# The mixer's wide projections as 512-column products over half the contraction

### What is the reference?

```python
z = x @ w_in
q_g, k_g, v_g, a_lr, r_g, q_r, k_r, v_r, g_r = jnp.split(z, _split_points(MIX_SPLITS), axis=-1)
log_a = jax.nn.log_sigmoid((a_lr @ w_gate_up + b_gate).astype(jnp.float32)) / GLA_TAU
...
qr = rotary(heads(q_r, RET_HEADS), pos)
kr = rotary(heads(k_r, RET_HEADS), pos) * (RET_DK ** -0.5)
...
y = jnp.concatenate([o_g.reshape(bsz, t_len, GLA_V), o_r.reshape(bsz, t_len, RET_V)], axis=-1) @ w_out
```

### What does the change do?

Of the wide projections, a unit now holds 512 columns over half of the contraction. A piece is 12 matmuls of 512 columns, and two of them, one for each half, fill a bank together; the engines that empty a bank do so once for both. A wide projection needs both of its units from its first chunk on. The order of the pieces, the places of the tree's steps and of the splits in the list, and the buffers that the later units go to change with it. One late raw buffer of the three still waits for all pieces, two only for the last piece that reads the first half of the input. k_g and q_g stay as they were.

```diff
-MIX = [("k_g", 0), ("q_g", 0), ("q_r", 0), ("q_r", 1), ("v_g", 0), ("k_r", 0), ("v_g", 1), ("k_r", 1),
-       ("r_g", 0), ("v_r", 0), ("r_g", 1), ("g_r", 0), ("g_r", 1), ("v_r", 1)]
+MIX = [("k_g", 0), ("q_g", 0), ("q_r", 0), ("q_r", 1), ("v_g", 0), ("v_g", 1), ("k_r", 0), ("k_r", 1),
+       ("r_g", 0), ("r_g", 1), ("v_r", 0), ("v_r", 1), ("g_r", 0), ("g_r", 1)]
+NARROW = ("k_g", "q_g")
...
+RAW_ORDER = (2, 3, 0, 1, 6, 8, 4, 7, 5)
+HI_FIRST, HI_ORDER = (4, 2, 3, 0, 1), (4, 2, 3, 0, 5, 6, 1)
...
+    for name, c in [("v_g", 0), ("v_g", 1), ("k_r", 0), ("v_g", 2), ("k_r", 1), ("v_g", 3), ("k_r", 2), ("k_r", 3)]:
+        order += chunk(name, c)
+    order += window("r_g") + chunk("v_r", 0) + window("g_r")
+    for c in range(1, NC):
+        order += chunk("v_r", c)
...
-        ("v_g", 0, 0): [("turn_kq",), ("split", 7), ("tree_diff",)],
+        ("v_g", 0, 0): [("turn_kq",), ("split", 8), ("tree_diff",)],
...
-    tree_at = order.index(("k_r", 0, 2))
-    for n in range(2 * NC):
-        after.setdefault(order[tree_at + n], []).insert(0, ("tree", n))
+    tree_at = order.index(("v_g", 1, 2))
+    for n, at in enumerate((0, 1, 2, 4, 5, 6, 8, 10)):
+        after.setdefault(order[tree_at + at], []).insert(0, ("tree", n))
...
-            elif n >= U_FFN[0] and slots is RAW_SLOT:
-                e.wait_ge(piece_done, len(pieces))
-            elif n >= U_FFN[0]:
+            elif slots is RAW_SLOT and slots[n] >= RING:
+                e.wait_ge(piece_done, len(pieces) if slots[n] == RING + 1 else first_half_used)
+            elif slots is HI_SLOT and n >= U_FFN[0]:
...
+            def half_piece(b, j, un, c0, n_rows):
+
+                wait_split(e, un)
+                if b >= PROJ and not j:
+                    e.wait_ge(piece_free[b % PROJ], b // PROJ)
+                wh, wl = parts(un, XK)
+                c = slice(c0 % XHALF, c0 % XHALF + n_rows)
+                for k in range(XK):
+                    kk = XK * j + k
+                    mm = products(ps[0:n_rows, b % PROJ, :], xp_hi[:, c0 // XHALF, kk, c], xp_lo[:, c0 // XHALF, kk, c], wh[:, k, :], wl[:, k, :],
+                                  kk == 0, kk == KD - 1)
+                mm.then_inc(piece_done, 1)
...
-                s = slice(256 * j, 256 * j + 256)
-                dst = kr_tok[:, c, s]
-                link(rotate(dst, piece_no[("pre", name, j, c, un)], P, c))
+                p = ("pre", name, j, c, un)
+                for i in range(2):
+                    link(rotate(kr_tok[:, c, 256 * i:256 * i + 256], piece_no[p], place[p], i, P, c))
```

More of the change, by code:

```diff
@@ L100 @@
 PLAIN = {ffn_out_units(l)[i] for l in range(DEPTH) for i in PLAIN_GROUPS}
[L103 to L108, removed]
 def unit_before(slots, n):
@@ L118, in turn_of, with hi_slot @@
     return sum(slots[m] == slots[n] for m in slots if m <= n)
-RAW_SLOT = slots_of(RING, RING_LATE, 2, list(range(N_UNITS)))
-HI_SLOT = slots_of(HI, HI_LATE, HI, [n for n in range(N_UNITS) if n not in PLAIN])
+RAW_ORDER = (2, 3, 0, 1, 6, 8, 4, 7, 5)
+HI_FIRST, HI_ORDER = (4, 2, 3, 0, 1), (4, 2, 3, 0, 5, 6, 1)
+def hi_slot(m):
+    m -= N_MIX
+    return (m + N_MIX) % HI if m < 0 else HI_FIRST[m] if m < HI else HI_ORDER[(m - HI) % HI_LATE]
+RAW_SLOT = {n: n % RING if n < N_MIX else RAW_ORDER[(n - N_MIX) % RING_LATE] for n in range(N_UNITS)}
+HI_SLOT = {n: hi_slot(m) for m, n in enumerate(n for n in range(N_UNITS) if n not in PLAIN)}
 def splits_up_to(n):
@@ L223, in mix_steps, with chunk, window @@
 def mix_steps():
[L225 to L232, removed]
+    def chunk(name, c):
+        return [(name, 0, c), (name, 1, c)]
+    def window(name):
+        return [(name, 0), (name, 1)]
+    order = [("k_g", 0, c) for c in range(NC)] + [("q_g", 0)] + window("q_r")
+    for name, c in [("v_g", 0), ("v_g", 1), ("k_r", 0), ("v_g", 2), ("k_r", 1), ("v_g", 3), ("k_r", 2), ("k_r", 3)]:
[3 more added lines that the diff above has]
+        order += chunk("v_r", c)
     unit = {p: MIX.index(p[:2]) for p in order}
@@ L237, in mix_steps @@
         ("k_g", 0, 1): [("low_rank", 1), ("split", 3)],
[L238 to L241, removed]
-        ("v_g", 0, 0): [("turn_kq",), ("split", 7), ("tree_diff",)],
[L243 to L246, removed]
+        ("k_g", 0, 2): [("gates",), ("split", 4), ("gates_pre",)],
@@ L247, in mix_steps @@
+        ("q_g", 0): [("split", 5)],
+        ("q_r", 0): [("split", 6), ("gates_ln",)],
+        ("q_r", 1): [("gates_sum",)],
+        ("v_g", 0, 0): [("turn_kq",), ("split", 8), ("tree_diff",)],
+        ("v_g", 1, 1): [("suffix",), ("prefix_keys",)],
+        ("k_r", 0, 0): [("tree_exp",)],
+        ("k_r", 1, 0): [("tree_mul", 0)],
+        ("k_r", 1, 1): [("turn_ret", "q_r")],
         ("r_g", 1): [("turn_ret", "k_r")],
-        ("v_r", 0, 1): [("turn_keys_g",), ("ret_scores",)],
+        ("v_r", 0, 0): [("turn_keys_g",), ("ret_scores",)],
@@ L249, in mix_steps @@
         ("g_r", 0): [("gla_out",)],
-        ("v_r", 0, 2): [("gla_norm",)],
-        ("g_r", 1): [("gla_inc",)],
-        ("v_r", 1, 0): [("turn_mix", 0)],
-    }
-    tree_at = order.index(("k_r", 0, 2))
-    for n in range(2 * NC):
-        after.setdefault(order[tree_at + n], []).insert(0, ("tree", n))
-    states_from = {"v_g": order.index(("k_r", 0, 1)), "v_r": order.index(("r_g", 1))}
+        ("v_r", 0, 1): [("gla_norm",)],
+        ("v_r", 1, 1): [("gla_inc",)],
+        ("v_r", 0, 2): [("turn_mix", 0)],
+    }
@@ L258, in mix_steps @@
+    tree_at = order.index(("v_g", 1, 2))
+    for n, at in enumerate((0, 1, 2, 4, 5, 6, 8, 10)):
+        after.setdefault(order[tree_at + at], []).insert(0, ("tree", n))
+    states_from = {"v_g": order.index(("v_g", 0, 2)), "v_r": order.index(("r_g", 1))}
     steps = [("low_rank", 0), ("split", 2)]
     tail = []
-    done = 7
+    done = 8
     for n, p in enumerate(order):
         steps.append(("pre" if p[0][0] in "kv" else "win",) + p + (unit[p],))
-        while tail and n >= states_from[tail[0][1]]:
+        while tail and n >= states_from[tail[0][1]] and n != len(order) - 2:
@@ L264, in mix_steps @@
             steps.append(tail.pop(0))
-        if p[0][0] == "v":
-            tail.append(("state",) + p)
+        if p[0][0] == "v" and p[1]:
+            tail += [("state", p[0], 0, p[2]), ("state", p[0], 1, p[2])]
         steps.extend(after.get(p, []))
-        if n < len(order) - 1 and end[done - HI] < n and first.get(done, len(order)) - n <= EARLY:
+        if n < len(order) - 1 and end[unit_before(HI_SLOT, done)] < n and first.get(done, len(order)) - n <= EARLY:
             done += 1
@@ L350, in build @@
         a_lr = sb("a_lr", [P, T])
-        v_tok = sb("v_tok", [P, 3, 256])
+        v_tok = sb("v_tok", [P, 2, 512])
         la_win, cum = sb("la_win", [P, GG, TP]), sb("cum", [P, GG, TP])
@@ L422, in build @@
         PROJ = 3
+        place, n_full = {}, 0
+        for p in pieces:
+            place[p] = n_full
+            n_full += p[1] in NARROW or p[2]
         STARTERS = 28
@@ L445, in wait_piece, with whole @@
         def wait_piece(e, *key):
-            n = next(m for p, m in piece_no.items() if p[:-1] == key)
+            n = next(m for p, m in place.items() if p[:-1] == key)
             e.wait_ge(piece_free[n % PROJ], n // PROJ + 1)
+        def whole(name, j):
+            return name in NARROW or j == 1
         def bank_free(e, g):
@@ L460, in bank_free @@
                 e.wait_ge(sem("last_made%d" % l), i + 1)
+        first_half_used = 1 + max(n for p, n in piece_no.items() if p[1] == "v_r" and p[3] < NC // 2)
         used = [None] * N_UNITS
@@ L584, in _ @@
             e.wait_ge(sem("gla_row_loaded"), 16)
-            for j in range(2):
-                wait_piece(e, "win", "r_g", j)
+            wait_piece(e, "win", "r_g", 1)
             e.tensor_tensor(z_r["r_g"][:, :, :], z_r["r_g"][:, :, :], bc(gla_g[:, :], 1, GH), ALU.mult).then_inc(sem("gla_gained"), 1)
             e.wait_ge(sem("ret_rows_loaded"), 32)
-            for j in range(2):
-                wait_piece(e, "win", "g_r", j)
+            wait_piece(e, "win", "g_r", 1)
             for j in range(2):
@@ L672, in win @@
             def win(name, j, un):
-                piece(piece_no[("win", name, j, un)], un, WIN0, NT)
-            def pre(name, j, c, un):
-                piece(piece_no[("pre", name, j, c, un)], un, c * P, P)
+                p = ("win", name, j, un)
+                if name in NARROW:
+                    piece(piece_no[p], un, WIN0, NT)
+                else:
+                    half_piece(place[p], j, un, WIN0, NT)
+            def pre(name, j, c, un):
+                p = ("pre", name, j, c, un)
+                if name in NARROW:
+                    piece(piece_no[p], un, c * P, P)
+                else:
+                    half_piece(place[p], j, un, c * P, P)
             def gates():
@@ L752, in state @@
                 n = state_no[(name, j, c)]
-                wait_piece(e, "pre", name, j, c)
+                wait_piece(e, "pre", name, 1, c)
```

(80 more changed lines are left out.)

### Where does the old version spend its time?

How to read it: one execution, slowest core, us unless ns; L and a number is a source line. 1 busy time by engine, 2 the same in 40 slices (tenths; PEclk the granted TensorE clock), 3 DMA queues, 4 the chain that set the end, 5 groups by cost and what they waited for, 6 DMA issues and landing times.

```text
span 432.6 us, 6462 instructions; the slowest of 8 cores (429.4 to 432.6 us)
## 1 busy us (share of the span) xinstructions
PE 415.4 (96%) x2472; PEld 301.4 (70%) x2472; DVE 347.6 (80%) x630; ACT 268.5 (62%) x345; POOL 18.1 (4%) x36
## 2 busy tenths in 40 slices
PE   8899999999999999999999999999989999999993
PEld 8799998999999756666556554677645656556550
DVE  1557955886834668999999878899989999999955
ACT  2558522451435576998687855696726997687740
POOL 4000100000020001000000000000000000000000
PEclk9999999999999999999999999999989999999998
DMA  7999820231409999999999999999999999999600
GB/s 168 353 327 319 274 98 0 99 126 58 140 36 273 313 350 345 306 341 345 340 342 345 348 333 342 296 353 336 332 348 284 359 327 337 342 348 346 233 11 25
DMA packets 17712, 114.61 MB, mean 265 GB/s; under 512 B 2189, under 2 KB 2453, under 8 KB 5010
## 3 DMA queue, kind: packets, MB, share of 16 engines
q1 hardware_dynamic: 16306, 109.94, 76.3%
q0 software_dynamic: 1376, 4.26, 3.1%
HBM read 112.35 MB, written 1.84 MB: 264 GB/s over the span
## 4 chain that ended last, share of the span: by engine, by line
PE 55%; DVE 33%; DMA 5%; ACT 3%; issue 3%; SPq 0%; ACTq 0%; DVEq 0%
PE ps L622 14%; DVE w_lo L1229 14%; PE ps L624 13%; PE ps L623 13%; DVE late_lo L1229 7%; PE ps L854 6%; DMA w_raw<-w_units 5%; DVE u L1529 2%; DVE u L1525 1%; ACT w_hi L1005 1%; DVE x_tok L1499 1%; DVE xn L1495 1%; DVE h_lo L1546 1%; PE ps L939 1%; PE ps L723 1%
## 5 line engine op out<-in xcount | busy, mean ns | idle before, releaser
L1229 DVE TENSOR_TENSOR w_lo<-w_raw,w_hi 128x2048 fp32r<-128x2048 f32 x57 | 128.8, 2286 | 24.2 <-ACT w_hi L1005 24.1
L1005 ACT ACTIVATE w_hi<-w_raw 128x2048 fp32r<-128x2048 f32 x57 | 108.1, 1914 | 14.4 <-DMA w_raw<-w_units 14.3
L622 PE MATMUL ps<-w_hi,xp_hi 128*128 128x256 f32 (+1 forms) x280 | 81.8, 292 | 1.4 <-DVE w_lo L1244 1.0
L623 PE MATMUL ps<-w_hi,xp_lo 128*128 128x256 f32 (+1 forms) x280 | 79.0, 282 | 0.0
L624 PE MATMUL ps<-w_lo,xp_hi 128*128 128x256 f32 (+1 forms) x280 | 79.0, 282 | 0.0
L624 PE MATMUL ps<-w_lo,x_hi 128*72 128x512 f32 (+1 forms) x148 | 55.6, 375 | 0.0
L622 PE MATMUL ps<-w_hi,x_hi 128*72 128x512 f32 (+1 forms) x140 | 54.7, 391 | 0.0
L623 PE MATMUL ps<-w_hi,x_lo 128*72 128x512 f32 (+1 forms) x140 | 53.2, 380 | 0.0
L622 PEld LDWEIGHTS ps<-w_hi,xp_hi 128*128 128x128 f32 (+1 forms) x280 | 50.7, 181 | 3.4 <-DVE w_lo L1244 1.5
L623 PEld LDWEIGHTS ps<-w_hi,xp_lo 128*128 128x128 f32 (+1 forms) x280 | 50.8, 181 | 0.1
L624 PEld LDWEIGHTS ps<-w_lo,xp_hi 128*128 128x128 f32 (+1 forms) x280 | 50.8, 181 | 0.0
(11 more groups left out here) (260 smaller groups left out, 686.7 us busy)
## 6 DMA issues: line engine op xcount, KB each, us to landing
w_raw<-w_units SPq DMA_DIRECT2D x72, 1024.0 KB, 14.7
late_raw<-w_units SPq DMA_DIRECT2D x27, 1024.0 KB, 15.4
rows<-ln_rows POOLq DMA_DIRECT2D x8, 288.0 KB, 12.2
xp_raw<-x_slots SPq DMA_DIRECT2D x4, 512.0 KB, 10.9
w_raw<-w_units SPq DMA_DIRECT2D x2, 512.0 KB, 10.5
tabs<-tabs_in SPq DMA_DIRECT2D x1, 817.0 KB, 17.4
ret_new<-f_r POOLq DMA_DIRECT2D x1, 768.0 KB, 11.2
ss_r<-ret_in SPq DMA_DIRECT2D x1, 512.0 KB, 11.4
```

Source lines behind the costliest of these rows:

```text
L622: e.matmul(out, hi, wh, start=start, stop=False)
L623: e.matmul(out, lo, wh, start=False, stop=False)
L1005: e.activation(lead_of(n), raw(n), ACT.Copy).then_inc(hi_made, 1)
L1229: e.tensor_tensor(low(n), raw(n), lead_of(n).bitcast(F32), ALU.subtract).then_inc(lo_made, 1)
```

### How fast was the old version?

| | us |
|---|---|
| three timed runs | 433.54 (432.51 to 433.93) |
| the profiled execution's own time | 434.34 |
| its span on the slowest core | 432.6 |
| TensorE busy | 415.4 (96%) |
| TensorE weight load busy | 301.4 (70%) |
| VectorE busy | 347.6 (80%) |
| ScalarE busy | 268.5 (62%) |

### What was expected?

TensorE was taken to bound the mixer; 2 to 3 us from wider products plus about 1.4 us from an earlier split, less some 0.4 us at the last bank, gave 3.0 to 4.0 us saved: 429.8 us, range 426.0 to 433.4.

### Did it help?

New time over old: 0.9914, so faster.

The changed kernel took 430.01 us (median of five runs, 429.37 to 430.73), the kernel before 433.54 us (432.51 to 434.94). The ratio is 0.9914, with a 95% interval of 0.9893 to 0.9936: faster by 3.5 us.

The account below looks back on a forecast made before the run.

Parts of the forecast that it names:

- The width: Mixer's wide projections: 24 wide matmuls replacing 48 narrow ones save about 0.23 us per 128-token chunk, counted as 2 to 3 us.
- the feared cost of the larger weight load: Wide projections: a 128-column weight load may keep wide matmuls slightly further apart, so 2 to 3 us instead of 2.7.
- The split ahead of the retention state: Mixer's end: buffers freed earlier let a late unit's split on VectorE finish sooner, ahead of the state's copy; saves about 1.4 us.
- Emptying the last bank whole: Mixer's end: emptying the last bank whole, with all four heads' state after it, gives back some 0.4 us.
- the sum (3.0 to 4.0 us): Whole kernel: total saving from wide products and the earlier split, less the loss at the last bank.
- its second term: Mixer's end: the late unit's split done sooner, ahead of the retention state's copy, saving about 1.4 us.
- The rival: Mixer: needing both units at once delays tree and rotations, TensorE stalls 6 us or so, 436 us; slower had chance 0.12.
- The feed-forward layers moved as a whole: Behind the mixer: feed-forward layers keep their work and should move forward as a whole; no separate size given.
- the earlier loads: Feed-forward layers: two late buffers start loading earlier, a reason for those layers moving forward; no separate size given.

### Why was the prediction right, and where it was not?

**The main cause.** The prediction said 429.8 us, 3.7 us under the kernel before; measured were 430.01 us, 3.5 us under it. TensorE sets the pace of the mixer, and a 512-column product with its weight load costs it less than two of 256 columns with theirs. With all else of the change left in place and only the width undone, the kernel took 433.98 us where the changed one took 430.76 us on the same chip, and its mixer was 2.64 us longer in the traces. That is four fifths of the 3.24 us by which the change shortens the mixer.

**The width: right, and a little more than priced.** The prediction priced the wide products at 2 to 3 us, from starts 0.120 us apart for 256 columns and 0.230 us for 512 columns with 72 weight columns. With 128 weight columns the wide starts are 0.2277 us apart, so the feared cost of the larger weight load did not come. From the turning of the GLA keys to the retention output TensorE's pieces take 80.47 us before, 79.95 us with narrow products in the new order and 77.32 us in the changed kernel. The last holds a wait of 0.74 us for the tree's mask that the narrow one does not have: the width is worth 79.95 - (77.32 - 0.74) = 3.37 us of TensorE's time, above the range, of which 2.63 us are left. The Trainium skill, "TensorE: Matmul & The Clock Gate", section "Back-to-back issue gap", gives N / 2.4 + 2.5 ns for an isolated matmul. By it a wide product in place of two narrow ones would save about 2.5 ns, an estimate from that formula; the traces here show 239.1 - 227.7 = 11.4 ns, and the measurement decides.

**The split ahead of the retention state: this step failed.** The prediction saw a load of 11.44 us, a split and then the copy of the state in the chain of the slowest core, and priced the split's delay at 1.4 us. It is worth at most 0.3 us there, and nothing on the other cores. With that split moved behind the state in the kernel before, the time from the last bank to the copy stayed at 2.21 us (2.22 before), and cores 4 to 7 of that chip spanned 430.3 us against 430.6 us. TensorE's own queue was as long: the last state stands in it behind the scores of two heads, and between that state and the retention output stand the scores of the other two. On seven of the eight cores of the kernel before, TensorE went from the last piece to the output without a gap. On the slowest ScalarE was still rounding the late unit, until 141.88 us, when the last bank was full: it copied that bank 0.5 us later, and the output (L807) waited for the copy of the state. TensorE's last two steps on core 4, and then on the slowest core:

```profile
142.97 0.60 PE L801 MATMUL ps<-ss_r,q_rd 128*72 128x128 f32 x4
143.41 1.04 PE L807 MATMUL ps<-s_r,q_rd 128*72 128x128 f32 x8
```

```profile
144.15 0.60 PE L801 MATMUL ps<-ss_r,q_rd 128*72 128x128 f32 x4
144.86 1.09 PE L807 MATMUL ps<-s_r,q_rd 128*72 128x128 f32 x8
```

The starts lie 0.44 us and 0.71 us apart: the chain named what came last, but by 0.27 us only.

**Emptying the last bank whole: priced at 0.4 us, measured at 0.96 us.** But 0.9 us of state updates, half of them of an earlier chunk and half of the last one, had stood ahead of the last piece and now stand behind it. Taken over the whole stretch to the retention output, all of TensorE's work other than the pieces is 21.03 us before and 20.94 us after. So this is mostly work that changed places.

**What filled the gap.** Of the 3.24 us, 2.63 us are the width; the pieces gain another 80.47 - 79.95 = 0.52 us without it. Of that, 0.44 us is a wait for a tree mask that the kernel before has at 72 us and the kernel with narrow products has not. The last 0.09 us lies in the steps between the pieces. That these parts come from the tree's places is argued from the waits, not run by itself. So it was partly luck that the sum (3.0 to 4.0 us) came out: of its second term 0.3 us at most was there, on one core, and in its place order gave about 0.6 us that had not been counted.

**The rival.** It said that needing both units at once would make TensorE wait some 6 us. VectorE did come closer to full on the slowest core, 20.25 of 22 us between 38 and 60 us, and TensorE did wait for a split there, 0.4 to 1.4 us on four of the eight cores. The kernel before has such a wait too, 0.34 us near 36 us on every core. The GLA keys are copied at 42.40 us against 42.54 us (medians of the cores), so in the median nothing of it can be told from the spread of the first loads; but the four cores that waited copy their keys last, and the slowest of all waited longest. What that wait costs the kernel was not run. The tree's new places help to keep it from falling behind: with its steps on consecutive half pieces the mixer is 1.52 us longer.

**The feed-forward layers moved as a whole: right.** From the first norm's output to the end the kernel takes 265.6 to 267.3 us on any core, before and after. The prediction gave the earlier loads as a reason; with the late buffers loaded after the last piece again, no stretch of the mixer or the norm changed, and on cores 4 to 7 of its chip the mean span stayed 3.0 us under the kernel before. The loads were not what the next layer waited for.

### What carries over to other kernels?

Where TensorE sets the pace, price a wider product by the distance of starts in your own trace, and look there too for the waits that the shorter stretch uncovers: here 0.74 of 3.37 us went back to one. Before a wait in the chain is priced, look at what the engine that would profit has to do until then: on seven of eight cores TensorE's own queue was as long as the split that seemed to hold it. And when pieces are made longer and less often emptied, move the steps that stand behind the longer emptying, or part of the gain goes into new waits.

### What was not expected of the hardware?

From the first norm to the end the cores of the changed kernel fall into two groups, about 265.7 and 267.1 us. The windows from 300 to 330 us of cores 0 and 1 of the changed kernel show it (the third number from the end is the mean granted clock):

```profile
300.00:330.00 30.00, 26.49 (x122) 15.74 (x122) 28.71 (x44) 16.26 (x14) 1.59 (x3) 1.00 0.98 318
```

```profile
300.00:330.00 30.00, 27.02 (x114) 15.74 (x113) 27.66 (x44) 15.03 (x13) 1.59 (x3) 0.94 0.98 318
```

All five cores of the second group have 0.94 there, the three of the first 1.00. In the kernel before the slowest core has 0.94 there as well (another core of it takes 267.3 us at 1.00, from some other cause). At the end of the short convolution TensorE had been idle for 2.16 us on it before its starts moved apart:

```profile
314.02 0.40 PE L623 MATMUL ps<-w_hi,h_lo 128*72 128x512 f32 x1
314.25 0.39 PE L624 MATMUL ps<-late_lo,h_hi 128*72 128x512 f32 x1
316.81 0.45 PE L622 MATMUL ps<-w_hi,h_hi 128*72 128x512 f32 x1 [2.16 <-DVE h_lo L1546]
317.10 0.56 PE L623 MATMUL ps<-w_hi,h_lo 128*72 128x512 f32 x1
317.46 0.63 PE L624 MATMUL ps<-late_lo,h_hi 128*72 128x512 f32 x1
317.88 0.63 PE L622 MATMUL ps<-w_hi,h_hi 128*72 128x512 f32 x1
```

From 0.23 us they go to 0.43 us, the lower of the clock's two levels (1.2 GHz in place of 2.4). The idle time alone does not decide it. At the same place of the changed kernel core 0 and core 1 were idle for 2.14 and 2.15 us, and 5 us earlier for 0.65 and 0.68 us; core 0 kept its starts 0.23 us apart, core 1 did not:

```profile
312.32 0.45 PE L636 MATMUL ps<-w_hi,h_hi 128*72 128x512 f32 x1 [2.14 <-DVE h_lo L1586]
312.61 0.39 PE L637 MATMUL ps<-w_hi,h_lo 128*72 128x512 f32 x1
312.84 0.39 PE L638 MATMUL ps<-late_lo,h_hi 128*72 128x512 f32 x1
```

```profile
310.91 0.65 PE L636 MATMUL ps<-w_hi,h_hi 128*72 128x512 f32 x1 [2.15 <-DVE h_lo L1586]
311.37 0.63 PE L637 MATMUL ps<-w_hi,h_lo 128*72 128x512 f32 x1
311.79 0.63 PE L638 MATMUL ps<-late_lo,h_hi 128*72 128x512 f32 x1
```

What sets the two cores apart stays open. On core 1 seven steps of 0.43 us, from 311.37 to 314.35 us, cost 1.4 us, the distance of the two groups. So some cores lose 1.4 us at a place that the change does not touch, and it is one of the reasons why single runs spread by as much.
